# First feed-forward network by seven block products in place of eight, in an eight-core Trainium2 layer

**Trace summary.** The page is one execution under the profiler, slowest core; times in us unless marked ns, Lnnn a source line. Parts: engine busy times, 40 slices in busy tenths (PEclk is TensorE's granted clock), DMA queues, the critical chain, the costliest instruction groups (busy, mean ns, idle before and its releaser), DMA issues. The chain is left out here.

```text
span 989.0 us, 15390 instructions; the slowest of 8 cores (970.5 to 989.0 us)
## 1 busy us (share of the span) xinstructions
PE 845.8 (86%) x6526; PEld 744.9 (75%) x6526; DVE 552.8 (56%) x717; ACT 291.7 (29%) x436; POOL 248.6 (25%) x179
## 2 busy tenths in 40 slices
PE   1999999999999999669887979895498876868887
PEld 0999999999999999559887976773387744544544
DVE  5544445334554446636563655338832258879996
ACT  4210011001111102312268325543400055355543
POOL 0434322333323333450000001002302133314333
PEclk9999999999999999879997995785555577979999
DMA  8232233332333223333123301003302189959890
GB/s 257 62 88 86 89 102 88 93 93 75 97 105 96 78 75 105 91 105 107 43 67 109 94 7 54 1 1 107 107 7 76 49 251 334 325 180 319 299 322 25
DMA packets 34941, 115.48 MB, mean 117 GB/s; under 512 B 5928, under 2 KB 6824, under 8 KB 34872
## 3 DMA queue, kind: packets, MB, share of 16 engines
q1 hardware_dynamic: 31656, 105.01, 34.0%
q0 software_dynamic: 3072, 9.44, 3.3%
q10 hardware_dynamic: 144, 0.04, 0.0%
HBM read 113.60 MB, written 0.87 MB: 116 GB/s over the span
## 5 line engine op out<-in xcount | busy, mean ns | idle before, releaser
L242 PE MATMUL ring_f<-f_nh,wide_hi_f 128*128 128x260 f32 x704 | 199.9, 284 | 7.9 <-DVE f_nl L312 6.4
L244 PE MATMUL ring_f<-f_nh,wide_lo_f 128*128 128x260 f32 x704 | 199.7, 284 | 0.0
L243 PE MATMUL ring_f<-f_nl,wide_hi_f 128*128 128x260 f32 x704 | 199.1, 283 | 0.0
L228 DVE CAST wide_hi_f<-wide_raw 128x1024 fp32r<-128x1024 f32 (+1 forms) x68 | 47.2, 694 | 193.2 <-PE ring_f L244 193.2
L242 PEld LDWEIGHTS ring_f<-f_nh,wide_hi_f 128*128 128x128 f32 x704 | 133.4, 190 | 8.8 <-issue 7.2
L244 PEld LDWEIGHTS ring_f<-f_nh,wide_lo_f 128*128 128x128 f32 x704 | 133.3, 189 | 0.0
L243 PEld LDWEIGHTS ring_f<-f_nl,wide_hi_f 128*128 128x128 f32 x704 | 133.2, 189 | 0.0
L230 DVE TENSOR_TENSOR wide_lo_f<-wide_raw,wide_hi_f 128x1024 fp32r<-128x1024 f32 (+1 forms) x68 | 127.7, 1879 | 2.3
L1914 DVE TENSOR_TENSOR stream_lo<-stream_raw,stream_hi 128x1024 fp32r<-128x1024 f32 x61 | 102.4, 1710 | 18.8 <-ACT stream_hi L1907 11.8
L242 PE MATMUL ring_f<-f_hh,wide_hi_f 128*128 128x260 f32 x352 | 99.7, 283 | 1.1 <-POOL f_hl L445 1.1
L244 PE MATMUL ring_f<-f_hh,wide_lo_f 128*128 128x260 f32 x352 | 99.3, 282 | 0.0
(11 more groups left out here) (386 smaller groups left out, 1542.1 us busy)
## 6 DMA issues: line engine op xcount, KB each, us to landing
wide_raw<-in_up SPq DMA_DIRECT2D x44, 512.0 KB, 4.0
stream_raw<-in_up SPq DMA_DIRECT2D x35, 512.0 KB, 6.4
wide_raw<-in_w_in SPq DMA_DIRECT2D x27, 512.0 KB, 3.8
stream_raw<-in_down SPq DMA_DIRECT2D x21, 512.0 KB, 6.1
wide_raw<-in_down SPq DMA_DIRECT2D x16, 448.0 KB, 3.5
stream_raw<-in_w_gate SPq DMA_DIRECT2D x12, 512.0 KB, 11.2
stream_raw_early<-in_up SPq DMA_DIRECT2D x9, 512.0 KB, 6.2
wide_raw<-in_down SPq DMA_DIRECT2D x8, 512.0 KB, 3.8
```

Of the source, the lines that this page charges most:

```text
L228: self.nc.vector.tensor_copy(hi, raw).then_inc(self.rounded, 1)
L242: self.nc.tensor.matmul(out, wh, hi[:, k, c], start=k == 0, stop=False)
L243: self.nc.tensor.matmul(out, wh, lo[:, k, c], start=False, stop=False)
L244: return self.nc.tensor.matmul(out, wl, hi[:, k, c], start=False, stop=k == kn - 1)
```

**Timings so far.**

| what | value |
|---|---|
| time, median of 3 runs | 992.22 us |
| profiled execution: time | 990.84 us |
| profiled execution: span of the slowest core (core 3) | 989.0 us |
| spans of the 8 cores | 970.5 to 989.0 us |
| PE busy | 845.8 us (86%), 6526 matmuls |
| VectorE (DVE) busy | 552.8 us (56%) |
| ScalarE (ACT) busy | 291.7 us (29%) |
| GpSimd (POOL) busy | 248.6 us (25%) |
| mean granted TensorE clock, core 3 | 0.880 |
| DMA, mean over the span | 117 GB/s |

**Reference program.**

```python
def rms_norm(x, g, eps=NORM_EPS):
    xf = x.astype(jnp.float32)
    y = xf * lax.rsqrt(jnp.mean(xf * xf, axis=-1, keepdims=True) + eps)
    return (y * g.astype(jnp.float32)).astype(x.dtype)

def swiglu_ffn(x, g, wg, wu, wd):
    h = rms_norm(x, g)
    return (jax.nn.silu(h @ wg) * (h @ wu)) @ wd

# in layer():
    x = x + 0.5 * swiglu_ffn(x, ffn1_norm, ffn1_wg, ffn1_wu, ffn1_wd)
    h = rms_norm(x, mix_norm)
    p = h @ w_in
...
    x = x + merged @ w_out
    x = x + 0.5 * swiglu_ffn(x, ffn2_norm, ffn2_wg, ffn2_wu, ffn2_wd)
```

**Change tried.** In 19 of the 22 chunks (all but the first three, `CLASSIC`), the gate and up tile are multiplied together as one 2 x 2 block product. The rows of a pair are its two tiles, the inner blocks are the two halves of the 1024 inputs, and the columns are the two token halves; seven block products (Strassen's scheme in the form with shared sums) replace eight. It needs four sums of weight blocks for each pair and four forms of the tokens, made once. Two of the weight sums are made by DMAs of GpSimd's queue that add to what lies at their destination (one of them onto a block that SyncE loads in addition), the other two by VectorE. The results of the block products are combined by VectorE and ScalarE out of PSUM. The high parts of the weights go from VectorE to ScalarE, the product of gate and up and its split from GpSimd to VectorE and ScalarE; GpSimd keeps the additions to x and issues the adding DMAs. Weight parts lie in four buffers in place of two. The down tiles keep their 3 matmuls for each inner block and token half. The diff, cut to its core:

```diff
+CLASSIC, ENTRIES = 3, 4
...
+class Halved:
+
+
+
+    HK = DK // 2
...
+    def product(self, out, wh, wl, hi, lo, start, stop, shared=False):
+
+        self.nc.tensor.matmul(out, wh, hi, start=start, stop=False, skip_group_check=shared)
+        self.nc.tensor.matmul(out, wh, lo, start=False, stop=False, skip_group_check=shared)
+        return self.nc.tensor.matmul(out, wl, hi, start=False, stop=stop, skip_group_check=shared)
...
+    def dve_forms(self, dve, a, b, i):
+
+
+        nc = self.nc
+        one, two = slice(0, HALF), slice(HALF, TOK)
+        if i == 0:
+            nc.vector.tensor_tensor(a[:, :, one], a[:, :, one], a[:, :, two], ALU.subtract).then_inc(self.formed, 1)
+        if i == 1:
+            nc.vector.tensor_tensor(a[:, :, two], b[:, :, two], a[:, :, two], ALU.subtract).then_inc(self.formed, 1)
+        if i == 2:
+            dve.wait_ge(self.formed, 2)
+            nc.vector.scalar_tensor_tensor(b[:, :, two], a[:, :, one], -1.0, b[:, :, two], ALU.mult, ALU.subtract).then_inc(self.formed, 1)
+        if i == 3:
+            dve.wait_ge(self.formed, 3)
+            nc.vector.scalar_tensor_tensor(b[:, :, one], b[:, :, two], -1.0, b[:, :, one], ALU.mult, ALU.subtract).then_inc(self.formed, 1)
...
+    def tiles_of(self, u):
+        s = u["w"] % RAW_DEPTH
+        gate, up = self.wide.raw[:, s], self.wide.raw[:, s + 1]
+        return gate[:, 0:self.HK], gate[:, self.HK:DK], up[:, 0:self.HK], up[:, self.HK:DK]
...
+    def sp_s3(self, sp, u, src):
+
+        n = u["n"]
+        if n >= 2:
+            sp.wait_ge(self.corner_low, n - 1)
+        sp.dma_start(self.s3[:, n % 2], src).then_inc(self.s3_in[n % 2], 16)
+
+    def pool_add(self, pool, u, src_up, src_gate):
+
+
+        n, w = u["n"], u["w"]
+        self.wait_raw(pool, w + 1)
+        self.nc.gpsimd.dma_start(self.tiles_of(u)[2], src_up, accum_op=ALU.add).then_inc(self.up_added[(w // 2) % (RAW_DEPTH // 2)], 16)
+        pool.wait_ge(self.s3_in[n % 2], 16 * (n // 2) + 16)
+        self.nc.gpsimd.dma_start(self.s3[:, n % 2], src_gate, accum_op=ALU.add).then_inc(self.s3_added[n % 2], 16)
+
+    def wait_up_added(self, eng, u):
+        eng.wait_ge(self.up_added[(u["w"] // 2) % (RAW_DEPTH // 2)], 16 * u["adds"] + 16)
+
+    def dve_sums(self, dve, u):
+
+        nc, n = self.nc, u["n"]
+        self.wait_raw(dve, u["w"])
+        self.wait_up_added(dve, u)
+        a11, a12, s1, _ = self.tiles_of(u)
+        if n:
+            dve.wait_ge(self.sum_low, n)
+        nc.vector.tensor_tensor(self.sums[:, 0], s1, a11, ALU.add).then_inc(self.chained, 1)
+        dve.wait_ge(self.chained, n + 1)
+        nc.vector.tensor_tensor(self.sums[:, 1], self.sums[:, 0], a12, ALU.add).then_inc(self.summed, 1)
...
+        if what == "up":
+            self.wait_up_added(act, u)
+            self.wait_slot(act, u["up"])
+            self.nc.scalar.activation(self.halves_of(u["up"])[0], self.wide.raw[:, (u["w"] + 1) % RAW_DEPTH], ACT.Copy).then_inc(self.up_high, 1)
...
+    def pe_pair(self, pe, u, hi, lo):
+
+
+
+
+        n, t, HK = u["n"], u["t"], self.HK
+        X, Y, Z, W = self.ring.half(t, 0), self.ring.half(t, 1), self.ring.half(t + 1, 0), self.ring.half(t + 1, 1)
+        gate, s24, up = (self.halves_of(u[e]) for e in ("gate", "s24", "up"))
+        s3 = self.dh[:, n % 2], self.dl[:, n % 2]
+        plain = lambda row, half: [(self.columns(hi, row * HK + k, half), self.columns(lo, row * HK + k, half)) for k in range(HK)]
+        form = lambda i: [(self.fh[:, i, k], self.fl[:, i, k]) for k in range(HK)]
+
+        def block(out, weights, at, moving, start):
+            for k, (mh, ml) in enumerate(moving):
+                mm = self.product(out, weights[0][:, at + k], weights[1][:, at + k], mh, ml, start and k == 0, k == HK - 1, True)
+            return mm
+
+        index = self.wide.units[u["w"]][2]
+        self.ring.claim(pe, t)
+        pe.wait_ge(self.wide.split_done, index + 1)
+        block(X, gate, 0, plain(0, 0), True).then_inc(self.p1_mm, 1)
+        if n == 0:
+            pe.wait_ge(self.form_low, 1)
+        pe.wait_ge(self.wide.split_done, index + 2)
+        block(Y, up, 0, form(0), True).then_inc(self.p5_mm, 1)
+        if n == 0:
+            pe.wait_ge(self.form_low, 4)
+        self.ring.claim(pe, t + 1)
+        pe.wait_ge(self.sum_low, n + 1)
+        block(Z, s24, 0, form(2), True).then_inc(self.p6_mm, 1)
+        pe.wait_ge(self.p1_out, n + 1)
+        block(X, gate, HK, plain(1, 0), False).then_inc(self.used, 1)
+        pe.wait_ge(self.p5_out, n + 1)
+        block(Y, s24, HK, plain(1, 1), False).then_inc(self.used, 1)
+        pe.wait_ge(self.u2_out, n + 1)
+        pe.wait_ge(self.corner_low, n + 1)
+        block(Z, s3, 0, form(1), False).then_inc(self.p7_mm, 1)
+        block(W, up, HK, form(3), True).then_inc(self.used, 1)
...
+    def dve_u2(self, dve, u):
+        n = u["n"]
+        dve.wait_ge(self.p6_mm, n + 1)
+        dve.wait_ge(self.p1_out, n + 1)
+        self.nc.vector.tensor_tensor(self.u2, self.ring.half(u["t"] + 1, 0), self.p1[:, n % 2], ALU.add).then_inc(self.u2_out, 1)
+
+    def dve_gate_second(self, dve, u, gate):
+
+        n = u["n"]
+        dve.wait_ge(self.used, u["s24"] + 1)
+        dve.wait_ge(self.u2_out, n + 1)
+        dve.wait_ge(self.c11_out, n + 1)
+        self.ring.read(self.nc.vector.tensor_tensor(gate[:, HALF:TOK], self.ring.half(u["t"], 1), self.u2, ALU.add), u["t"])
+
+    def dve_up(self, dve, u, up):
+
+        nc, n, t = self.nc, u["n"], u["t"]
+        dve.wait_ge(self.p7_mm, n + 1)
+        nc.vector.tensor_tensor(self.u3, self.ring.half(t + 1, 0), self.p1[:, n % 2], ALU.add).then_inc(self.u3_out, 1)
+        dve.wait_ge(self.u3_out, n + 1)
+        dve.wait_ge(self.p5_out, n + 1)
+        nc.vector.scalar_tensor_tensor(up[:, HALF:TOK], self.u3, -1.0, self.p5[:, n % 2], ALU.mult, ALU.subtract).then_inc(self.c22_out, 1)
+        dve.wait_ge(self.used, u["up"] + 1)
+        self.ring.read(nc.vector.scalar_tensor_tensor(up[:, 0:HALF], self.ring.half(t + 1, 1), -1.0, self.u3, ALU.mult, ALU.subtract), t + 1)
...
+                    h.act_keep(act, u, "p1")
+                    if i:
+                        high(c - 1)
+                    h.act_keep(act, u, "p5")
+                    if isinstance(ahead, list):
+                        h.act_gate_first(act, u, gate[:, c % 2])
+                        for v in ahead:
+                            h.act_tile(act, v, kn)
+                    else:
+                        h.act_high(act, ahead, "gate")
+                        h.act_high(act, ahead, "corner")
+                        h.act_gate_first(act, u, gate[:, c % 2])
+                        h.act_high(act, ahead, "s24")
+                        h.act_high(act, ahead, "up")
+                    h.act_gate_second(act, u, gate[:, c % 2], gated)
...
+                    if i:
+                        if c - 1 >= CLASSIC:
+                            h.dve_up(dve, stages_of[c - 1], up[:, (c - 1) % 2])
+                        product(c - 1)
+                    if not tiles:
+                        h.dve_sums(dve, ahead)
+                    h.dve_u2(dve, u)
+                    if not tiles:
+                        h.dve_low(dve, ahead, "gate")
+                    if i:
+                        low(c - 1, first_c)
+                    if not tiles:
+                        h.dve_low(dve, ahead, "corner")
+                    h.dve_gate_second(dve, u, gate[:, c % 2])
+                    if not tiles:
+                        h.dve_low(dve, ahead, "s24")
+                        h.dve_low(dve, ahead, "up")
+                    else:
+                        for v in tiles:
+                            h.dve_tile(dve, v, kn)
...
             norm.pool(pool)
+            def add(c, u):
+                h.pool_add(pool, u, a["up1"][2 * c + 1][:, DK // 2:DK], a["up1"][2 * c][:, 0:DK // 2])
+
+            add(*stages[0][0][CLASSIC])
+            add(*stages[0][0][CLASSIC + 1])
             for part, n in enumerate(UP):
                 ups, downs = stages[part]
-                if part:
-                    ring.wait(pool, stages[part - 1][1][-1][1])
-                for j, (_, t) in enumerate(ups):
-                    if j % 2 == 0:
-                        continue
-                    c, b = first[part] + j // 2, (first[part] + j // 2) % 2
-                    ring.was_read(pool, t)
-                    ring.was_read(pool, t - 1)
-                    nc.gpsimd.tensor_tensor(up[:, b], gate[:, b], up[:, b], ALU.mult).then_inc(hid_up, 1)
-                    pool.wait_ge(hid_up, c + 1)
-                    nc.gpsimd.tensor_copy(hh[:, j // 2], up[:, b]).then_inc(hid_high, 1)
-                    pool.wait_ge(hid_high, c + 1)
-                    nc.gpsimd.tensor_tensor(hl[:, j // 2], up[:, b], hh[:, j // 2].bitcast(F32), ALU.subtract)\
-                      .then_inc(hid_split, 1)
-                for j, (_, t) in enumerate(downs):
```

(156 more changed lines are left out.)

225 lines of the change are left out of this document (209 added, 16 removed).

**After the run.** Run time went down by 1.4%.

| | time, us | ratio to before, 95% interval |
|---|---|---|
| before, median of 10 runs | 992.38 | |
| changed, median of 9 runs | 980.8 | 0.9863 (0.9844 to 0.9881) |

The median of the changed kernel includes disturbed executions (up to 1020.44 us), which the ratio leaves out; by the ratio the gain is 992.38 x 0.0137 = 13.6 us. The profiled execution has a span of 977.9 us on core 3, where before has 989.0.

The account below looks back on a forecast made before the run. The prediction took TensorE to set the pace in the first FFN, from about 25 to 400 us. It summed 992.2 - 27.1 (matmuls removed) + 8 (part starts) + 2 (ends and forms) = 975 us, range 965 to 988.

Parts of the forecast that it names:

- The ceiling: First FFN: 19 pairs each lose 12 matmuls of 0.119 us, 27.1 us in all, the most the change could gain.
- VectorE's 9.2 us of work fit into a pair's 10.0 us: Steady pairs of the first FFN: VectorE's load of 9.2 us fits, so pairs run nearly at TensorE's pace.
- under half of the time: First FFN before the change: VectorE was said to work for under half of the time.
- Loads land in 4.0 us: First FFN: loads were expected to land in 4.0 us, far ahead of their use.
- The two part starts cost 6 to 10 us: Starts of the FFN's two later parts: VectorE's sums wait for late adding transfers, 3 to 5 us for each part.
- 2 us more are lost at the ends and in the forms of the tokens: At the ends and in the first part's forms of the tokens: a further loss of 2 us.
- The rival, slow low parts and a pair of 12 us: FFN pairs: low parts stay at 1.84 us, sums wait, pairs take 12 us not 11.4; 1003 us, slower given 0.09.
- The sum: Whole kernel: 992.2 - 27.1 + 8 + 2 = 975 us, range 965 to 988.

**Why the prediction was right in direction and too high in the gain.**

**The main cause of the result.** The change takes 228 matmuls off TensorE, worth 27.1 us at 0.119 us each, and got 13.6 us (ratio 0.9863). About 12 us were lost at the starts of the second and third part of the FFN, where the DMAs that make weight sums came late by a loop: ScalarE waits for the first pair's adding DMA before it takes down tile 6 (counted from 0) out of PSUM, GpSimd adds that tile to x before it issues the second pair's adding DMA, and VectorE's sums, which need that DMA, stand ahead of work that TensorE waits for. Another 2.1 us went to a longer drain of GpSimd (the instruction that ends its part of a block, ahead of the barrier) at the end of the FFN. With the adding DMAs of the first two pairs queued two down tiles earlier and nothing else changed, the kernel took 966.7 us, ratio 0.9762, TensorE no longer waited at the part starts, and the last matmul of the down tiles started at 378.6 us in place of 391.9 (407.6 before the change; medians of the cores).

- **The ceiling: each pair saves 12 matmuls of 0.119 us, 27.1 us in all, and all of it lies on the path.** Right. With those DMAs queued earlier the last down matmul came 29.0 us before the original's: 27.1 us, and about 1.5 us that the original lost itself (it issued 204 and 205 matmuls, not 211, in its windows from 250 and from 350 us, where TensorE twice waited 0.6 us for GpSimd's low part of the hidden tile). With three pairs made plain tiles again, the first part took 4.5 us more, where 36 matmuls make 4.3 us.
- **VectorE's 9.2 us of work fit into a pair's 10.0 us, since GpSimd's arithmetic leaves the stretch.** Right, though the step's "under half of the time" for VectorE before the change misread one of its two windows (25.70 and 21.74 of 50 us). The low parts took 1.22 us (1.23 expected, 1.84 before), 512 and 520 elements 0.69 to 0.70 us, the operations out of PSUM 0.42 to 0.43 us (0.4 estimated), and TensorE issued 211 matmuls in 25 us at steady pairs, as before. The Trainium skill, page "SBUF — State Buffer", section "Who interferes with whom", says that a VectorE instruction with two SBUF inputs contends with a GpSimd instruction that reads SBUF; the two durations, 1.84 us beside GpSimd's arithmetic and 1.22 us without it, agree.
- **Loads land in 4.0 us, far ahead of use.** Too low, without harm by itself: they took 6.4 us in the changed kernel, and the adding DMAs 5.6 us in the median. TensorE did not wait for the plain loads. At the start of part two, core 3, the second pair's two adding DMAs took 7.4 and 10.7 us, beside loads issued just behind them and with the DMA engines busy for 0.86 to all of the time. That was not in the forecast, and that the loads slowed them is argued from these times, not shown by a run of its own. By the fit of the Trainium skill, page "DMA: Bandwidth & Descriptors", section "Anatomy of one DMA — SWDGE (gpsimd) path", 256 KB through GpSimd's queue would be an estimated 2.6 us; the 5.6 us of the trace decide.
- **The two part starts cost 6 to 10 us, taken as 8, since the adding DMAs stand behind additions to x.** This is the term that was mis-sized: it measured 12.0 us (20.0 us to be had in those parts, 8.0 us got). A second profile with the same FFN instructions, in which only the new semaphores were left uncleared, puts it at 9.6 us, so the size is known to some 2 us. The mechanism was named rightly, but only half of it was seen. ScalarE waits for the first adding DMA (4.45 us) ahead of taking down tile 6 out of PSUM, so the second adding DMA, which stands behind that tile's addition to x, is issued at 157.5 us. With only ScalarE's two steps exchanged it is issued at 153.9 us and lands in 3.8 us, not 7.4, before the next loads begin; the kernel took 967.3 us, and the last down matmul came at 380.7 us, which gives back 11.2 of 13.3 us. Two more pieces were not in the sum: the first copy out of PSUM in a part waits for all additions to x (2.3 us of TensorE's time in part three), and after a wait of 2.5 us on core 3 the granted clock was 0.50, where 10 matmuls pass in 2 us and not 17. On that core the lower clock makes 3.5 us and the waits 9.1 us.
- **2 us more are lost at the ends and in the forms of the tokens.** Of the right size by luck. The first part, with the forms, lost nothing: it gained 7.7 us where its 5 pairs make 7.1 us. The 2.1 us were lost behind the FFN, in GpSimd's drain ahead of the barrier, 4.5 us in place of 1.4. The original kernel with 38 tiny DMAs of GpSimd, the number that the change adds, showed the same (4.35 us); with one it took 1.48 us, and with the new semaphores left uncleared the changed kernel won back only 0.2 us.
- **The rival, slow low parts and a pair of 12 us,** did not come: the low parts took 1.22 us in the steady pairs. Its price had a gap too: three low parts at 1.84 us make 11.0 us of work for a pair, and the last 1 us up to 12 was not worked out.
- **The sum.** 992.4 - 27.1 + 12.0 + 2.1 = 979.4 us, less the 0.6 us by which the first part did better, is 978.8 us, the time that the ratio gives (0.9863 x 992.38 = 978.8). The forecast was 975 us, with a range of 965 to 988: a gain of 17.2 us, of which 13.6 us came (1.4% of the time, with an interval of 0.9844 to 0.9881 for the ratio, clear of no change). That the terms add up to 0.1 us is partly chance, as they come from one profile of each kernel.

What stays open: why the second adding DMA lands in 5 us on some cores and in over 7 us on others, and what the waits are due to that remain, up to 3 us on a core, when only ScalarE's two steps are exchanged.

**What to carry to other kernels.**

When a stage hands its work ahead across a change of phase, write down for each engine the order of its instructions there and follow a late transfer through all of them: the price is set by what stands behind the wait in the same queue, here taking a tile out of PSUM and through it the next transfer's issue, and by what the late transfer then runs beside. A transfer whose data have long landed should be issued as early as its queue permits, and an engine should clear what others need before it waits for something new. Steady state can be costed by durations (it was right to 0.03 us an instruction here); the two phase changes lost about 12 of the 27 us.

**What the runs showed of the hardware that I had not expected.**

- GpSimd's drain at the end of a block grows with the number of DMAs that it issued in it: 1.38 us with none, 1.48 with one, 4.35 with 38 of 2 KB, 4.04 with 32 adding DMAs of 256 KB, 4.5 with 38 of these. About 1.3 us of each is its last arithmetic. That is (4.35 - 1.38) / 38 = 0.08 us for each DMA, the same as from 32 to 38 ((4.54 - 4.04) / 6), and it is on the path when GpSimd's last work is near the end of the block.
- An adding DMA is dear for the DMA engines. The page's rows of the queue of GpSimd go from 3072 packets, 9.44 MB and 3.3% of the 16 engines' span to 8544, 19.40 MB and 9.8%: 9.8% of 16 x 977.9 us less 3.3% of 16 x 989.0 us is 1011 us for 9.96 MB, 0.10 us for each KB. The other queue has 34.4% for 110.00 MB, 5382 us, 0.05 us for each KB. It is not GpSimd's queue as such: before the change its DMAs, which do not add, took 3.3% of 16 x 989.0 us for 9.44 MB, 522 us or 0.06 us for each KB. Part of it may be the smaller packets (1.8 for 3.2 KB), which I did not separate. With the adding DMAs queued two down tiles earlier this cost TensorE nothing.

```profile
q0 software_dynamic: 3072, 9.44, 3.3%
```

- Two neighbouring cores differ in how fast a DMA lands. In the changed kernel at the start of part two, in each of the pairs 0 and 1, 2 and 3, 4 and 5, 6 and 7, the adding DMA of the second pair of tiles landed in 5.0 to 5.5 us on the core that issued it first and in 7.2 to 7.5 us on the one that issued it 0.6 to 1.4 us later. The kernel with the semaphores left uncleared shows the same (5.2 to 5.4 and 7.2 to 7.7 us). What the two share is not shown.
